# Hybrid diffusion step on eight cores: another order of loads and of the second norm in the first layer

## The edit

The second slab of w_qk is issued ahead of x's second half, which goes in two transfers with a semaphore each; the rotary tables go in halves. The second half's norm (squares on GpSimd for chunks 0 to 4, on ScalarE for 5 to 7) stands in one piece behind the second block, ahead of all v tiles, and `nv`, the number of v tiles of each block, shifts. The tables are scaled in halves, too. Before the first `qk` stand 40 products of 128 columns, and before the second half's sums 8 of 512 columns, into a bank that is overwritten later; nothing reads them.

```diff
+def by_pool(l, w, c, hf):
+    return (l, w, hf) == (0, 0, 1) and c < 5
@@ proj_order
-    nv = [[0, 4, 2, 2, 2, 2, 0], ...][l]
+    nv = [[0, 0, 2, 4, 2, 2, 2, 0], ...][l]
...
-                if l == 0 and b == 1:
-                    if n == 3:
-                        groups += [[v] for v in here]
-                elif here and (n >= 1 or len(here) > 3):
+                if here and (n >= 1 or len(here) > 3):
                     groups.append([here.pop(0)])
...
-    extra = {5: [("nsa", l, 0, c, 1) for c in range(8)]}
-    extra[7] = [("nsq", l, 0, 1, c) for c in range(8)] + [("nrs", l, 0, 1), ("ntw", l, 0, 0, 1)]
+    extra = {5: [("nsa", l, 0, c, 1) for c in range(5)]}
+    extra[7] = [("nsa", l, 0, c, 1) for c in range(5, 8)] + [("nsq", l, 0, 1, c) for c in range(8)]
+    extra[7] += [("nrs", l, 0, 1), ("ntw", l, 0, 0, 1), ("ntw", l, 0, 1, 1)]
     for c in range(8):
-        here = extra.setdefault(8 + c // 2, [])
-        here += ([("ntw", l, 0, c + 1, 1)] if c < 7 else []) + [("nap", l, 0, c, 1)]
+        extra[7] += ([("ntw", l, 0, c, 1)] if c > 1 else []) + [("nap", l, 0, c, 1)]
+    extra[7].append(("tabx", l, 1))
@@ loads, on GpSimd's queue
                     if n == 5:
-                        e.dma_start(out=tab[0], in_=cos_d).then_inc(tab_first, 16)
-                        e.dma_start(out=tab[1], in_=sin_d).then_inc(tab_first, 16)
-                        e.dma_start(out=xT[:, :, half(1)], in_=x_d[:, :, half(1)]).then_inc(x_ld[1], 16)
+                        e.dma_start(out=tab[0][:, half(0)], in_=cos_d[:, half(0)]).then_inc(tab_first[0], 16)
+                        e.dma_start(out=tab[1][:, half(0)], in_=sin_d[:, half(0)]).then_inc(tab_first[0], 16)
+                    if n == 6:
+                        for i in range(2):
+                            e.dma_start(out=xT[:, 4 * i:4 * i + 4, half(1)], in_=x_d[:, 4 * i:4 * i + 4, half(1)]) \
+                                .then_inc(x_ld[1 + i], 16)
+                        e.dma_start(out=tab[0][:, half(1)], in_=cos_d[:, half(1)]).then_inc(tab_first[1], 16)
+                        e.dma_start(out=tab[1][:, half(1)], in_=sin_d[:, half(1)]).then_inc(tab_first[1], 16)
                     b = slab_buf[it[1:]]
                     e.dma_start(out=slabs[b][:], in_=src_of[it[1]][it[2], it[3]]).then_inc(slab_ld[b], 16)
@@ TensorE, nsq
                     if (l, w, hf, c) == (0, 0, 1, 0):
                         e.wait_ge(q_ln, count("qn", it))
+                        for i in range(8):
+                            e.matmul(bank(5), onesb[:], h3[:, 0, half(0)], start=True, stop=True)
@@ TensorE, qk
                     ring_free(it)
+                    if n == 0:
+                        for i in range(40):
+                            e.matmul(bank(5)[:, 0:128], onesb[:], onesb[:], start=True, stop=True)
@@ VectorE, tabx
-                    e.wait_ge(tab_ld if n else tab_first, 32)
+                    e.wait_ge(tab_ld if i else tab_first[hf], 32)
                     for j in range(2):
-                        e.tensor_scalar(tab[2 + j], tab[j], qkg[:, 4 + 2 * j + i:5 + 2 * j + i], None, op0=ALU.mult) \
-                            .then_inc(tab_ok, 1)
+                        e.tensor_scalar(tab[2 + j][:, half(hf)], tab[j][:, half(hf)],
+                                        qkg[:, 4 + 2 * j + i:5 + 2 * j + i], None, op0=ALU.mult).then_inc(tab_ok, 1)
...
```

More of the change, by code:

```diff
@@ L64, in proj_order @@
     vs = [("v", l, s, t) for s in range(2) for t in range(8)]
-    nv = [[0, 4, 2, 2, 2, 2, 0], [2, 2, 2, 2, 2, 4, 2, 0], [2, 2, 2, 2, 2, 2, 0], [2, 2, 2, 2, 2, 4, 2, 0]][l]
+    nv = [[0, 0, 2, 4, 2, 2, 2, 0], [2, 2, 2, 2, 2, 4, 2, 0], [2, 2, 2, 2, 2, 2, 0], [2, 2, 2, 2, 2, 4, 2, 0]][l]
     nv += [0] * (8 - len(nv))
@@ L189, in mlp_order @@
     elif l + 1 < DEPTH:
-        out += [("tab", l + 1), ("tabx", l + 1)]
+        out += [("tab", l + 1), ("tabx", l + 1, 0), ("tabx", l + 1, 1)]
     for g, (m, hf) in enumerate(F2_ORDER):
@@ L218, in whole_order @@
         out += ([("ntw", 0, 0, c, 0)] if c > 1 else []) + [("nap", 0, 0, c, 0)]
-    out.append(("tabx", 0))
+    out.append(("tabx", 0, 0))
     for l in range(DEPTH):
@@ L325, in build_program @@
     add_nth = {a: k for k, a in enumerate(adds)}
-    act_sq = {it[1:]: k for k, it in enumerate(i for i in order if i[0] == "nsa" and i[1:3] + i[4:] != (0, 0, 1))}
+    act_sq = {it[1:]: k for k, it in enumerate(i for i in order if i[0] == "nsa" and not by_pool(*i[1:]))}
     def f2_n(l, m, hf):
@@ L436, in build_program @@
         const_sp, const_pool, ones_set, scb_ok, small_ok = sem("const_sp"), sem("const_pool"), sem("ones_set"), sem("scb_ok"), sem("small_ok")
-        x_ld = [sem("x_ld0"), sem("x_ld1")]
+        x_ld = [sem("x_ld0"), sem("x_ld1"), sem("x_ld2")]
         slab_ld = [sem("slab_ld%d" % i) for i in range(NS)]
@@ L442, in build_program @@
         att_ld, ones_ok, tab_ld, tab_ok = sem("att_ld"), sem("ones_ok"), sem("tab_ld"), sem("tab_ok")
-        tab_first = sem("tab_first")
+        tab_first = [sem("tab_first0"), sem("tab_first1")]
         lam_p, lam_mm, lam_e = sem("lam_p"), sem("lam_mm"), sem("lam_e")
@@ L624, in pool_program @@
                     ins.then_inc(k_bf, 1)
-                elif kind == "nsa" and it[1:3] + it[4:] == (0, 0, 1):
+                elif kind == "nsa" and by_pool(*it[1:]):
                     c = it[3]
-                    if c == 0:
-                        e.wait_ge(x_ld[1], 16)
+                    if c % 4 == 0:
+                        e.wait_ge(x_ld[1 + c // 4], 16)
                     src = xT[:, c, half(1)]
@@ L706, in pe_program @@
                             e.wait_ge(ed_c, 48 * (l // 2 + 1))
-                    if (l, w, hf) == (0, 0, 1):
+                    if by_pool(l, w, c, hf):
                         e.wait_ge(n_sqp, c + 1)
@@ L941, in act_program @@
                 kind, n = it[0], nth[it]
-                if kind == "nsa" and it[1:3] + it[4:] != (0, 0, 1):
+                if kind == "nsa" and not by_pool(*it[1:]):
                     l, w, c, hf = it[1:]
@@ L948, in act_program @@
                     elif l == 0:
-                        e.wait_ge(x_ld[hf], 16)
+                        e.wait_ge(x_ld[2 * hf], 16)
                     else:
@@ L952, in act_program @@
                     if by_te(l, w, hf):
-                        if c >= 4:
+                        if c >= 4 and (w == 1 or hf == 0):
                             e.wait_ge(n_mm, nth["nsq", l, w, hf, c - 4] + 1)
@@ L962, in act_program @@
                             e.wait_ge(n_ad, add_nth[it[1:]] - 1)
-                    e.activation(out=nsq_slot(l, w, c, hf), in_=xT[:, c, half(hf)], func=AF.Square).then_inc(n_sq, 1)
+                    src = xT[:, c, half(hf)]
+                    if (l, w, hf) == (0, 0, 1):
+                        src = src.rearrange("p (b n) -> p b n", b=2)
+                    e.activation(out=nsq_slot(l, w, c, hf), in_=src, func=AF.Square).then_inc(n_sq, 1)
                 elif kind == "nrs":
@@ L1099, in dve_program @@
                 elif kind == "tabx":
-                    i = it[1] // 2
-                    e.wait_ge(tab_ld if n else tab_first, 32)
+                    l, hf = it[1:]
+                    i = l // 2
+                    e.wait_ge(tab_ld if i else tab_first[hf], 32)
                     for j in range(2):
-                        e.tensor_scalar(tab[2 + j], tab[j], qkg[:, 4 + 2 * j + i:5 + 2 * j + i], None, op0=ALU.mult) \
-                            .then_inc(tab_ok, 1)
-                        e.tensor_scalar(tab[j], tab[j], qkg[:, 2 * j + i:2 * j + i + 1], None, op0=ALU.mult) \
+                        e.tensor_scalar(tab[2 + j][:, half(hf)], tab[j][:, half(hf)],
+                                        qkg[:, 4 + 2 * j + i:5 + 2 * j + i], None, op0=ALU.mult).then_inc(tab_ok, 1)
+                        e.tensor_scalar(tab[j][:, half(hf)], tab[j][:, half(hf)],
+                                        qkg[:, 2 * j + i:2 * j + i + 1], None, op0=ALU.mult) \
                             ._wait_ge(tab_ok, 4 * n + 2 * j + 1).then_inc(tab_ok, 1)
@@ L1115, in dve_program @@
                     r = diff_nth(it)
-                    if r % 32 == 0:
-                        e.wait_ge(tab_ok, 4 * (l // 2 + 1))
+                    if r % 32 in (0, 8):
+                        e.wait_ge(tab_ok, 8 * (l // 2) + (8 if l or r % 32 else 4))
                     if r >= 2:
```

## What the kernel has to compute

```python
def rms_norm(x, g):
    y = xf * lax.rsqrt(jnp.mean(xf * xf, axis=-1, keepdims=True) + EPS)
    return (y * g).astype(x.dtype)

for l in range(DEPTH):
    mp = modulation(cond_ctx, w_ada[l], b_ada[l])
    hp = rms_norm(yp, norm_mix_g[l]) * (1 + mp[1]) + mp[0]   # ms, hs alike
    if l % N_MIXERS == 0:
        qp, kp, vp = diff_qkv(hp, w_qkv_diff[i], q_norm_diff_g[i], k_norm_diff_g[i])
        ...   # latent tokens: rope_2d on q and k; keys, values of both kinds
        o = softmax(q1 k1) v - lam * softmax(q2 k2) v    # shortened
    else:
        ...   # neighbourhood attention
    yp = yp + mp[2] * (op @ w_o_diff[i])
    yp = mlp_residual(yp, mp[3], mp[4], mp[5], norm_mlp_g[l], w_fc1[l], w_fc2[l])
```

## Where the time went without the edit

| | |
|---|---|
| median of 3 runs | 2011.93 us (2005.14 to 2013.8) |
| profiled execution | 2014.6 us; span of the slowest core (5) 2013.1 us |
| other cores' spans | 1997.6 to 2003.8 us |
| TensorE busy | 1879.1 us, 93% |
| ScalarE (ACT) busy | 1098.4 us, 55% |
| VectorE (DVE) busy | 978.1 us, 49% |
| GpSimd (POOL) busy | 316.5 us, 16% |

### Its profile

The page is one execution under the profiler, slowest core; times in us unless marked ns, Lnnn a source line. Parts: engine busy times, 40 slices in busy tenths (PEclk is TensorE's granted clock), DMA queues, the critical chain, the costliest instruction groups (busy, mean ns, idle before and its releaser), DMA issues.

```text
span 2013.1 us, 36914 instructions; the slowest of 8 cores (1997.6 to 2013.1 us)
## 1 busy us (share of the span) xinstructions
PE 1879.1 (93%) x13308; PEld 948.3 (47%) x13308; DVE 978.1 (49%) x1541; ACT 1098.4 (55%) x1612; POOL 316.5 (16%) x425
## 2 busy tenths in 40 slices
PE   1698999999999978999999899999999997799999
PEld 1244666444444445444444466644444444544444
DVE  1585555733134388533248655574312537863311
ACT  2577998632028797532048799964310768863200
POOL 1453111000005400000025411100000450000000
PEclk8898999999999999999999899999999997999999
DMA  9687555266438871385455675545843687325451
GB/s 183 136 163 168 112 106 106 43 128 125 74 70 156 193 235 71 71 144 100 83 87 132 178 130 100 100 77 87 144 76 72 126 181 228 116 43 92 82 120 43
DMA packets 61449, 235.39 MB, mean 117 GB/s; under 512 B 18144, under 2 KB 18272, under 8 KB 38752
## 3 DMA queue, kind: packets, MB, share of 16 engines
q0 software_dynamic: 35504, 160.53, 45.8%
q1 hardware_dynamic: 25776, 72.51, 10.2%
HBM read 350.55 MB, written 37.75 MB: 193 GB/s over the span
## 4 chain that ended last, share of the span: by engine, by line
PE 70%; ACT 13%; DMA 7%; issue 6%; DVE 3%; POOL 0%; ACTq 0%; DVEq 0%; SPq 0%; POOLq 0%
PE ps L930 22%; PE ps L916 22%; ACT work L1015 7%; PE ps L722 7%; PE ps L904 6%; PE ps L785 4%; PE ps L729 4%; PE ps L767 2%; DMA nk<-work 2%; DMA slab<-w_qk 2%; ACT work L1033 2%; ACT work L1037 1%; DMA slab<-w_ada 1%; PE ps L690 1%; DMA nv<-vst 1%
## 5 line engine op out<-in xcount | busy, mean ns | idle before, releaser
L916 PE MATMUL ps<-hT,slab 128*128 128x512 bf16 x2048 | 446.5, 379 | 2.8 <-ACT hT L974 2.8
L930 PE MATMUL ps<-work,slab 128*128 128x512 bf16 x2048 | 443.2, 379 | 0.0
L1015 ACT ACTIVATE work<-ps 128x1024 bf16<-128x1024 f32 x320 | 304.8, 1023 | 25.1 <-PE ps L767 24.8
L930 PEld LDWEIGHTS ps<-work,slab 128*128 128x128 bf16 x2048 | 200.4, 98 | 241.6
L916 PEld LDWEIGHTS ps<-hT,slab 128*128 128x128 bf16 x2048 | 199.4, 98 | 242.6 <-issue 4.6
L722 PE MATMUL ps<-hT,slab 128*128 128x512 bf16 x1024 | 246.5, 384 | 17.9 <-DMA slab<-w_qk 11.7
L785 PE MATMUL ps<-work 128*128 128x129 bf16 x2560 | 205.6, 223 | 1.0 <-DVE rsn_osb L1168 0.6
L1244 DVE SCALAR_TENSOR_TENSOR xT_sb<-ps,modT,xT_sb 128x512 f32<-128x512 f32 x64 | 48.0, 750 | 304.0 <-PE ps L930 304.0
L785 PEld LDWEIGHTS ps<-work 128*128 128x128 bf16 x2560 | 149.0, 98 | 73.9 <-issue 67.0
L963 ACT ACTIVATE sqs<-xT_sb 128x512 bf16<-128x512 f32 x70 | 43.4, 628 | 239.6 <-DVE xT_sb L1244 225.9
L722 PEld LDWEIGHTS ps<-hT,slab 128*128 128x128 bf16 x1024 | 100.5, 99 | 141.7 <-issue 26.5
(11 more groups left out here) (136 smaller groups left out, 2171.9 us busy)
## 6 DMA issues: line engine op xcount, KB each, us to landing
slab<-w_fc POOLq DMA_DIRECT2D x64, 1024.0 KB, 8.3
slab<-w_ada POOLq DMA_DIRECT2D x48, 1024.0 KB, 9.0
slab<-w_qk POOLq DMA_DIRECT2D x16, 1024.0 KB, 10.9
nk<-work SPq DMA_DIRECT2D x64, 256.0 KB, 4.4
nv<-vst SPq DMA_DIRECT2D x64, 256.0 KB, 4.3
tabs<-bias SPq DMA_DIRECT2D x16, 1024.0 KB, 6.5
hT<-bias SPq DMA_DIRECT2D x16, 1024.0 KB, 6.0
slab<-w_v POOLq DMA_DIRECT2D x8, 1024.0 KB, 9.6
```

What stands on the lines that cost most here:

```text
L916: ins = e.matmul(bank(n % 4), slab(it)[:, kc * 512 + (f % 4) * 128:kc * 512 + (f % 4) * 128 + 128], h3[:, kc, half(hf)], start=kc == 0, st ...
L930: ins = e.matmul(bank(g % 4), slab(it)[:, kc * 128:(kc + 1) * 128], h1T[:, kc, half(hf)], start=kc == 0, stop=kc == 31)
L1015: e.activation(out=PT[(n % 160 + 4) % 6], in_=ps[:, 1024 * (n % 2):1024 * (n % 2) + 1024], func=AF.Exp, scale=0.125)._wait_ge(sd_mm, n + 1 ...
```

## Forecast, written ahead of the run

The prediction took the kernel's start to be bound by loads, not TensorE. 17.4 us earlier less 6.9 for v tiles gives 10.5, up to 2 more back, less 1 to 2 for stores meeting loads: 2001 us, range 1996 to 2009.

## Timing with the edit

The edit hardly moved the run time (+0.42%).

The changed kernel is slower: 2020.12 us median of 8 runs against 2011.53 us for the kernel before, a ratio of 1.0042 (95% interval 1.003 to 1.0054). The medians differ by 8.6 us; the forecast was 2001 us. Each ratio in this text is formed from the fast runs alone of a kernel and of the kernel before taken with it, whose median ranged from 2009.2 to 2012.5 us, so the medians of all runs do not divide exactly to the ratios. The profiled execution took 2019.57 us, its slowest core was core 6.

A forecast was written before the change was run, and what follows sets the result against it.

The forecast's parts named there:

- The second w_qk slab, issued ahead of x, lands before TensorE needs it: Early loads: slab lands near 56 us instead of 71.8, so block 1 follows block 0 at 60 us without a gap.
- The norm starts near 70 us and the third block's first product ends near 81: Behind block 1: squares done by about 70 us, norm and modulation 0.7 to 0.8 us a chunk, product ends near 81.
- The third block's first product comes 17.4 us earlier, less 6.9 us for four v tiles put off: Third block: product ends near 81 instead of 98.4 us; four v tiles come later at 1.73 us each; net gain 10.5.
- The displaced v tiles fill TensorE's waits late in the stage; 1 to 2 us go to stores and slab loads that meet: Late stage, VectorE near its limit: v tiles may return up to 2 us; later stores meeting slab loads may cost 1 to 2.
- The meeting of stores and loads: Later stores and slab loads that meet each other: may cost 1 to 2 us.
- The dummies cost little: Dummy products fall into a 4.9 us wait and the wait for squares, so they cost little; no size given.
- A higher clock: Blocks 0 and 1: granted clock, 0.68 in the gap before, should be higher with the dummy products; no gain sized.
- The strongest way to the other side: x lands only near 75 us; one-piece norm without other TensorE work loses the whole gain, plus dummies: 2014 us; no separate chance.

## Afterwards

### Why the prediction was wrong

**The main cause.** The kernel became 8.6 us slower mainly because v tiles were moved into the time in which weight slabs are loaded. Each v tile is stored from one of two staging buffers, and ScalarE may write it again only when the store has landed. On core 6 of the changed kernel two such stores in a row took 9.64 and 16.79 us beside the slab loads; ScalarE waited 12.7 to 17.9 us for these stores in all, on the eight cores (3.1 to 5.7 before), and since it works in order, the q and k tiles behind stopped too. TensorE was busy 15.1 of 20 us from 120 to 140 us in the mean, against 19.9. With all of layer 0's stores of keys and values left at their time and size but reading another buffer, so that they hold nothing, the changed kernel went from a ratio of 1.0042 to 0.9995; with the v stores alone, to 1.0008. With norm and v tiles put back in the old order it went to 0.9997. Releasing the buffers gave the changed kernel 9.4 us and, done to the kernel before, 1 to 3 us (0.9994, with a wide interval of 0.997 to 1.0018). By my estimate the new stalls are therefore worth 6 to 8 us. The dummy products cost about 3.6 us more (1.0024 without them), which is about what the new load order gains by itself (4 us).

Step by step:

- *The second w_qk slab, issued ahead of x, lands before TensorE needs it.* Right. The 11.7 us wait for it is gone, and from 60 to 72 us TensorE was busy 10.9 us instead of 0.3.
- *The norm starts near 70 us and the third block's first product ends near 81.* Wrong by 13 us: it ended at 93.75. I took the landing of x and the squares (done near 70 us) as the limit. But the sums of squares, which TensorE adds up for the norm, use an accumulator bank (in PSUM) that the head norms of blocks 0 and 1 use as well, and wait for all of these. They run through VectorE at four operations of about 0.69 us per product, 22 us for eight, and on core 6 VectorE was 11.7 of 12 us busy from 60 to 72; the old 12 us gap had hidden this backlog. The last three squares, which stood in ScalarE's order behind the head norms, ended only at 81.5 us. The nk store that held a buffer until 77.8 us cost another 2.0 us on it. With no store holding anything, the sums' turn (with the dummies at its head) still came only at 74.1 to 78.6 us, by core. Then came 3.35 us of dummies, 1.74 of sums, 1.3 of root and 0.82 per chunk, one after the other, with nothing else for TensorE.
- *The third block's first product comes 17.4 us earlier, less 6.9 us for four v tiles put off.* The form of the sum was right and its first term mis-sized: on the slowest cores of the two kernels the product came 98.4 - 93.75 = 4.65 us earlier, and less 6.9 that is a loss of 2.3 us at that point. These are two different cores (5 and 6). Over all eight, the median start of the head norm's product right behind it went from 95.2 to 92.5 us, 2.7 us earlier, and the loss there is 4.2 us.
- *The displaced v tiles fill TensorE's waits late in the stage; 1 to 2 us go to stores and slab loads that meet.* This is the step that turned the sign. The meeting of stores and loads was named, but sized at 2 us without a row behind it. Releasing the buffers gave back 9.4 us. The kernel before showed the mechanism already: an nk store (of keys) of 13.67 us stands in its chain of waits at 124 us. It cost little there. The four v tiles that were put off had been written at 89.8 to 95.9 us on its core 5, when no slab was loading, and their stores landed in 2.1 us. The DMA view of 86 to 98 us has:

```profile
nv<-vst SPq DMA_DIRECT2D x4, 256.0 KB, 2.1
```

  Later in the kernel before, beside the loads, an nv store was issued at 104.1, 108.7, 116.5, 120.8 and 128.6 us, so that a buffer, of two in turn, had 12.1 us or more (116.5 - 104.1, 120.8 - 108.7); with nothing holding them, the new order issues them at 106.0, 111.4, 114.5 and 119.8, and a buffer has 8.4 to 8.5.
- *The dummies cost little.* Wrong, by 3.6 us (ratio 1.0024 without them). I put them into a 4.9 us wait of TensorE. But they stand behind the wait for the first slab, so they began at 49.34 us, when that had landed, and real products began at 53.77. The first two products then took 4.19 us instead of 5.87, but they ended 2.4 us later (2.3 in the median of the cores). A higher clock isn't shown as their doing: on core 5 the granted clock stood at 1.00 from 54 us on, with them and without them. The eight ahead of the sums took 3.35 us on the path, at half clock, and the sums behind them 1.74 us; without dummies the sums took 3.29 us (core 0). So about 1.8 us of the 3.35 was lost.
- *The strongest way to the other side*, as the prediction had it, was x landing only near 75 us. x's squares began at 67 us; the main loss came from what goes out, not from what comes in.

The load order alone, with the old order of norm and v tiles and without dummies, gave 0.9981 (0.9967 to 0.9995), about 4 us of the 12 us wait. There the sums of squares began 7.7 us earlier than in the kernel before (75.2 against 82.9 us, medians of the cores) and attention 6 us earlier (169.8 against 175.9). Where the rest went is not shown.

### What to carry to other kernels

When work is moved, look at what it writes out as well: count how long a staging buffer has until its next turn, and hold that against the longest landing that the trace shows while loads run, not against the median. A wait that is removed uncovers the next one at once; before its length is counted as gain, add up what the second-busiest engine still has to finish at that point, shared accumulator banks included. Dummy products that stand behind the wait that makes the gap are work; whether they pay ahead of it, no run here tried.

### What the runs showed of the hardware

- On core 6 of the changed kernel a 256 KB store landed in 2.0 us at the fastest and in 16.8 us beside slab loads from another queue; the w_v slab that ran against stores and loads took 21.7 us (9.6 on the same core of the kernel before). The Trainium skill, page "DMA: Bandwidth & Descriptors", section "Queues, rings and completion order", says that a DMA engine takes turns between the queues that have work, packet by packet. The trace agrees in so far as a store progresses beside the loads but is stretched eightfold; the turns themselves it does not show.
- VectorE and GpSimd slowed each other. Timeline of VectorE on core 6 of the changed kernel, while GpSimd squares x (67.05 to 73.4 us):

```profile
65.11 0.69 DVE L1148 TENSOR_TENSOR work<-work 128x512 f32<-128x512 f32 x1
65.72 0.69 DVE L1168 TENSOR_TENSOR work<-work,rs 128x512 f32<-128x512 f32 x1
...
71.32 1.21 DVE L1148 TENSOR_TENSOR work<-work 128x512 f32<-128x512 f32 x1
72.45 1.52 DVE L1168 TENSOR_TENSOR qO<-work,rs 128x512 bf16<-128x512 f32 x1
73.90 0.68 DVE L1138 TENSOR_TENSOR work<-ps,tabs 128x512 f32<-128x512 f32 x1
```

  Operations with both inputs in SBUF went from 0.69 to as much as 1.52 us, those that read a PSUM bank stayed at 0.68, and four squares took 4.93 us instead of the 4.03 us of the kernel before. In the kernel before, the squares fell into VectorE's idle time. The Trainium skill, page "SBUF — State Buffer", section "Who interferes with whom", says that a VectorE operation with two inputs in SBUF contends with a GpSimd operation that reads SBUF, and that the ports they share are an exclusive lock. The trace agrees in that both slow down and the operations that read PSUM do not; it does not show for how long the lock is held.
- A stall of TensorE also cost what follows it. On core 6 of the changed kernel it ran out of work at 72.9 us and at 132.5 us, and the granted clock stood at 0.50 of full speed, its lower level of 1.2 GHz, from 76 to 82 us and from 138 to 143 us, although it worked again from 79.4 and 139.0 us; a group of eight products took 3.41 us there and 1.73 us at full clock.
